# Eight, then twelve slots in the ring of weights, and LayerNorm vectors loaded from SyncE's queue

## The diff under test

`slot_order` lists for every chunk the slot that it uses. Two slots join the ring for chunks 72 and 73; they lie over the last third of QKT and over VB and wait for the end of the attention. Four more join at chunks 156 to 159, in the middle of the first pair's w2 chunks; they lie over XH and XL and wait for the last unit of `ple_gate`. The later pairs use twelve slots in turn. The vectors of the first LayerNorm move to biasB's place, those of the second to WH's and WL's place, and all these loads, with p, the router weights and the table, are issued by SyncE between the weights.

```diff
@@ -38,6 +38,7 @@
 RING = 6
+RING_LOOP = 12
 CW = 2048
 N_KVA, N_Q, N_V, N_G, N_M, N_PLE, N_O = 2, 24, 8, 32, 16, 2, 16
 N_PG = 4 * NP_
@@ -56,13 +57,38 @@
 UPS = 2 * W1C
 K_LOOP = K_PG + PAIR + N_PG
 LOOP_PANELS = 3
-assert N_Q % (4 * LOOP_PANELS) == 0 and 4 * LOOP_PANELS % RING == PAIR % RING == 0
+assert N_Q % (4 * LOOP_PANELS) == 0 and 4 * LOOP_PANELS % RING == PAIR % RING_LOOP == 0
 UNIT = CW // 4
 UBUF = 4
+def slot_order():
+    free = list(range(RING))
+    for k in range(K_LOOP + 2 * PAIR):
+        if k == K_M:
+            free += [6, 7]
+        if k == K_LOOP - 2 * W1C:
+            free += [8, 9, 10, 11]
+        free.append(free[k])
+    return free
+SLOT_OF = slot_order()
+FIRST_ATTENTION_FREE = RING + K_M
+FIRST_GATE_FREE = RING + 2 + K_LOOP - 2 * W1C
+assert SLOT_OF[FIRST_ATTENTION_FREE] == 6 and SLOT_OF[FIRST_GATE_FREE] == 8
+assert all(SLOT_OF[K_LOOP + c] == SLOT_OF[K_LOOP + c + RING_LOOP] for c in range(PAIR))
+def landing(k):
+    return 16 * SLOT_OF[:k + 1].count(SLOT_OF[k])
 def first_at(u):
@@ -113,13 +139,18 @@
         def sem(name):
             return ctx.enter_context(nc.semaphore(name))
+        def sb_pair(name, shape, dt, other):
+            a = sb(name, shape, dt)
+            return a, nc.alloc_sbuf_tensor_at(name + "_too", shape, other, offset=nc.sbuf_base - 4 * int(np.prod(shape[1:])))
         ring = sb("ring", [P, RING, CW])
         X = sb("X", [P, TT, D])
-        XH = sb("XH", [P, KT, SEQ], F32R)
-        XL = sb("XL", [P, KT, SEQ], F32R)
-        WH = sb("WH", [P, UBUF, UNIT], F32R)
-        WL = sb("WL", [P, UBUF, UNIT], F32R)
+        XH, XH32 = sb_pair("XH", [P, KT, SEQ], F32R, F32)
+        XL, XL32 = sb_pair("XL", [P, KT, SEQ], F32R, F32)
+        WH, WH32 = sb_pair("WH", [P, UBUF, UNIT], F32R, F32)
+        WL, WL32 = sb_pair("WL", [P, UBUF, UNIT], F32R, F32)
         biasB = sb("biasB", [P, HB, SEQ])
         QKT = sb("QKT", [P, 24, SEQ])
         KA = sb("KA", [P, KVA, SEQ])
@@ -160,9 +191,10 @@
         vecB = gates[0:HB, 0, 0:2, :].rearrange("h a b -> h (a b)")[:, 0:VEC]
         slots = VA[:, 0, 0:SLOTS]
         pnat = S[:, 0, :, :]
-        g1 = VB[:, :, :].rearrange("q t d -> q (t d)")
-        b1 = QKT[:, 16:24, :].rearrange("q a b -> q (a b)")
-        g2, b2 = g1, b1
+        g1 = biasB[:, 0:8, :].rearrange("q h k -> q (h k)")
+        b1 = biasB[:, 8:16, :].rearrange("q h k -> q (h k)")
+        g2 = WH32[:, :, :].rearrange("q a b -> q (a b)")
+        b2 = WL32[:, :, :].rearrange("q a b -> q (a b)")
         rt = gates[:, 1, 8, :]
         sig = gates[:, 1, 9:13, :].rearrange("q a b -> q (a b)").rearrange("q (t n) -> q t n", t=TT)
         XG = gates[:, 0, 0:8, :].rearrange("q a b -> q (a b)").rearrange("q (k s) -> q k s", k=KT)
@@ -192,7 +224,7 @@
         scratch = nc.dram_tensor("bias_vectors", [HA + HB, VEC], F32, kind="Internal").ap()
-        weights_in = [sem(f"weights_in{s}") for s in range(RING)]
+        weights_in = [sem(f"weights_in{s}") for s in range(RING_LOOP)]
         weights_used = sem("weights_used")
         wh_ready, wl_ready = sem("wh_ready"), sem("wl_ready")
         units_used = sem("units_used")
@@ -255,8 +287,15 @@
         H_Y, H_M, H_P, H_X1 = 8, 12, 16, 17
+        def wide(a):
+            return a.rearrange("q a b -> q (a b)")
+        slot_at = [ring[:, s, :] for s in range(RING)]
+        slot_at += [wide(QKT[:, 16:24, :]), wide(VB[:, :, :])]
+        slot_at += [wide(XH32[:, 0:8, :]), wide(XH32[:, 8:16, :]), wide(XL32[:, 0:8, :]), wide(XL32[:, 8:16, :])]
         def slot(k):
-            return ring[:, k % RING, :]
+            return slot_at[SLOT_OF[k]]
         def slot_kn(k, n):
             return slot(k).rearrange("q (k n) -> q k n", n=n)
@@ -264,20 +303,31 @@
         @block.sync
         def _(sp):
+            consumed = [(wl_ready, 4 * (k + 1)) for k in range(K_MOE)]
+            for u in range(UPS):
+                consumed += [(weights_used, 2 * u + 1), (weights_used, 2 * u + 2)]
+                if u >= PG_AHEAD:
+                    consumed.append((wl_ready, 4 * (K_PG + u + 1)))
+            consumed += [(weights_used, 2 * UPS + c + 1) for c in range(2 * W1C)]
+            attention_done = (y_ready, 32)
+            gates_done = (units_used, 4 * (K_PG + N_PG))
+            released = [None] * RING + consumed[:K_M] + [attention_done] * 2
+            released += consumed[K_M:K_LOOP - 2 * W1C] + [gates_done] * 4 + consumed[K_LOOP - 2 * W1C:]
             def load(k, src, width):
-                if k >= RING:
-                    last, count = released[k - RING]
-                    sp.wait_ge(last, count)
-                sp.dma_start(slot_kn(k, width), src).then_inc(weights_in[k % RING], 16)
-            released = [(wl_ready, 4 * (k + 1)) for k in range(K_MOE)]
-            for u in range(UPS):
-                released += [(weights_used, 2 * u + 1), (weights_used, 2 * u + 2)]
-                if u >= PG_AHEAD:
-                    released.append((wl_ready, 4 * (K_PG + u + 1)))
-            released += [(weights_used, 2 * UPS + c + 1) for c in range(2 * W1C)]
+                if released[k] is not None:
+                    sp.wait_ge(*released[k])
+                sp.dma_start(slot_kn(k, width), src).then_inc(weights_in[SLOT_OF[k]], 16)
+                if k == FIRST_ATTENTION_FREE + 1:
+                    sp.dma_start(g1, ln1_g.partition_broadcast(P).rearrange("p a d -> p (a d)")).then_inc(ln_in, 16)
+                    sp.dma_start(b1, ln1_b.partition_broadcast(P).rearrange("p a d -> p (a d)")).then_inc(ln_in, 16)
+                    sp.dma_start(pnat, p[0, 0].rearrange("(t q) c -> q t c", q=P)).then_inc(p_in, 16)
+                    sp.dma_start(WR, w_router.rearrange("(k p) e -> p k e", p=P)).then_inc(p_in, 16)
+                    sp.dma_start(slots, square[:, 3 * P:]).then_inc(p_in, 16)
+                if k == FIRST_GATE_FREE + 3:
+                    sp.dma_start(g2, ln2_g.partition_broadcast(P).rearrange("p a d -> p (a d)")).then_inc(ln2_in, 16)
+                    sp.dma_start(b2, ln2_b.partition_broadcast(P).rearrange("p a d -> p (a d)")).then_inc(ln2_in, 16)
             def rows(w, k0, nk, c0, width):
@@ -342,8 +392,8 @@
                 for c in range(PAIR):
                     src, width = expert_chunk(pair, c)
-                    sp.wait_ge(weights_used, i * PAIR + (PAIR + c - RING + 1))
-                    sp.dma_start(slot_kn(K_LOOP + c, width), src).then_inc(weights_in[(K_LOOP + c) % RING], 16)
+                    sp.wait_ge(weights_used, i * PAIR + (PAIR + c - RING_LOOP + 1))
+                    sp.dma_start(slot_kn(K_LOOP + c, width), src).then_inc(weights_in[SLOT_OF[K_LOOP + c]], 16)
             with sp.Fori(0, NPAIR - 1) as i:
                 pair_loads(i + 1, i)
@@ -415,8 +465,8 @@
                 n = 4 * d + q
                 more = 4 * LOOP_PANELS
                 if q == 0:
-                    count = 16 * (k // RING + 1)
-                    act.wait_ge(weights_in[k % RING], count if body is None else body * (16 * more // RING) + count)
+                    count = landing(k)
+                    act.wait_ge(weights_in[SLOT_OF[k]], count if body is None else body * (16 * more // RING) + count)
                 if n >= UBUF:
                     act.wait_ge(units_used, n - UBUF + 1 if body is None else body * (4 * more) + (n - UBUF + 1))
                 act.copy(WH[:, n % UBUF, :], slot(k)[:, UNIT * q:UNIT * q + UNIT]).then_inc(wh_ready, 1)
@@ -509,13 +559,6 @@
             for g in range(2, 4):
                 operand_hi(QKT, g)
-            act.dma_start(g1, ln1_g.partition_broadcast(P).rearrange("p a d -> p (a d)")).then_inc(ln_in, 16)
-            act.dma_start(b1, ln1_b.partition_broadcast(P).rearrange("p a d -> p (a d)")).then_inc(ln_in, 16)
-            act.dma_start(pnat, p[0, 0].rearrange("(t q) c -> q t c", q=P)).then_inc(p_in, 16)
-            act.dma_start(WR, w_router.rearrange("(k p) e -> p k e", p=P)).then_inc(p_in, 16)
-            act.dma_start(slots, square[:, 3 * P:]).then_inc(p_in, 16)
             act.wait_ge(ev_dve, P_M)
             act.wait_ge(ev_act, P_M)
             for n in range(2 * NP_):
@@ -580,8 +623,6 @@
             split_chunk(K_PG)
             act.wait_ge(x1_pool, 2)
             act.wait_ge(x1_dve, 2)
-            act.dma_start(g2, ln2_g.partition_broadcast(P).rearrange("p a d -> p (a d)")).then_inc(ln2_in, 16)
-            act.dma_start(b2, ln2_b.partition_broadcast(P).rearrange("p a d -> p (a d)")).then_inc(ln2_in, 16)
             act.wait_ge(rmax_ready, 1)
@@ -657,9 +698,9 @@
         @block.tensor
         def _(pe):
-            def arrived(k, more=0):
-                pe.wait_ge(weights_in[k % RING], more * 16 + 16 * (k // RING + 1))
+            def arrived(k):
+                pe.wait_ge(weights_in[SLOT_OF[k]], landing(k))
             def bank_pair(n):
                 return PS[:, 2 * (n % 2):2 * (n % 2) + 2, :]
@@ -924,7 +965,7 @@
                 if it is FIRST:
                     arrived(k)
                 else:
```

(2 more changed lines are left out.)

## The computation

```python
h = x @ w_in[i]                                   # 2048 x 8448
qa, ka, va, qb, kb, vb, ga, gb = jnp.split(h, SPLITS, axis=-1)
ya = band_attention(qa, ka, va, WIN_PREV, bias_a, attn_sinks[i])
yb = band_attention(qb, kb, vb, BAND_PREV, bias_b, None)
merged = jax.nn.sigmoid(ga) * (ya @ w_pa[i]) + jax.nn.sigmoid(gb) * (yb @ w_pb[i])
x = layer_norm(ALPHA * x + merged @ w_o[i], ln1_g[i], ln1_b[i])
combine = grouped_top2_combine(x, w_router, b_router)
for e in range(16):                               # w1, w3: 2048 x 1024, w2: 1024 x 2048
    he = jax.nn.silu(x @ w1[i, e]) * (x @ w3[i, e])
    moe = moe + combine[:, e:e + 1] * (he @ w2[i, e])
ple = jax.nn.sigmoid(x @ w_ple_gate[i]) * (p[i] @ w_ple[i])
x = layer_norm(ALPHA * x + moe + ple, ln2_g[i], ln2_b[i])
```

## Where the time went without the edit

| what | value |
|---|---|
| time, median of 3 runs (lowest, highest) | 1797.27 us (1795.73, 1798.31) |
| span of the profiled execution, which is timed by that span alone | 1794.5 us |
| TensorE matmul busy | 1586.5 us, 88% of the span |
| VectorE, ScalarE, GpSimd busy | 565.5, 437.9, 86.2 us |
| moved by DMA | 540.54 MB, mean 301 GB/s |
| chain that ended last | PE 62%, DMA 30%, DVE 4% |

### Its profile

How to read it: one execution, slowest core, us unless ns; L and a number is a source line. 1 busy time by engine, 2 the same in 40 slices (tenths; PEclk the granted TensorE clock), 3 DMA queues, 4 the chain that set the end, 5 groups by cost and what they waited for, 6 DMA issues and landing times.

```text
span 1794.5 us, 22460 instructions
## 1 busy us (share of the span) xinstructions
PE 1586.5 (88%) x8954; PEld 998.5 (56%) x8954; DVE 565.5 (32%) x982; ACT 437.9 (24%) x785; POOL 86.2 (5%) x83
## 2 busy tenths in 40 slices
PE   7999999999899989999888888878878878888884
PEld 7999899999898866556223223224224233232241
DVE  4555566655566674343001001101100100010014
ACT  4444455555455453332000000000000000000001
POOL 1100032222000010000000000000000000000001
PEclk9999999999899999999999999999999999999998
DMA  9755644544555535998998999999999999999993
GB/s 319 251 180 178 190 149 146 190 142 141 174 188 179 196 121 220 342 339 314 385 409 353 414 410 371 412 410 384 409 413 381 410 415 378 410 371 408 409 381 157
DMA packets 156697, 540.54 MB, mean 301 GB/s; under 512 B 11296, under 2 KB 14048, under 8 KB 139488
## 3 DMA queue, kind: packets, MB, share of 16 engines
q1 hardware_dynamic: 152000, 528.73, 77.0%
q10 hardware_dynamic: 3488, 6.78, 1.1%
q0 software_dynamic: 1152, 4.24, 0.7%
HBM read 537.58 MB, written 2.15 MB: 301 GB/s over the span
## 4 chain that ended last, share of the span: by engine, by line
PE 62%; DMA 30%; DVE 4%; issue 2%; SPq 1%; ACT 1%; ACTq 0%; POOL 0%; DVEq 0%
DMA ring<-in_w 30%; PE PS L686 23%; PE PS L938 12%; PE PS L699 12%; PE PS L951 7%; PE PS L913 4%; SPq L346 1%; PE PS L759 1%; PE PS L780 1%; PE PS L770 1%; PE PS L725 1%; PE PS L961 1%; PE PS L847 0%; ACTq L516 0%; DVE WL L1042 0%
## 5 line engine op out<-in xcount | busy, mean ns | idle before, releaser
L938 PE MATMUL PS<-ring,gates 128*64 128x512 f32 x2048 | 467.5, 597 | 105.1 <-DMA ring<-in_w 105.1
L1042 DVE TENSOR_TENSOR WL<-ring,WH 128x512 fp32r<-128x512 f32 x464 | 322.0, 702 | 309.8 <-ACT WH L422 305.9
L938 PEld LDWEIGHTS PS<-ring,gates 128*64 128x64 f32 x2048 | 158.6, 136 | 402.8 <-issue 402.7
L422 ACT CAST WH<-ring 128x512 fp32r<-128x512 f32 x464 | 284.2, 620 | 350.0 <-PE PS L686 181.1
L686 PE MATMUL PS<-XH,WH 128*128 128x256 f32 x1152 | 332.1, 288 | 6.1 <-DVE WL L1042 4.5
L686 PE MATMUL PS<-XL,WH 128*128 128x256 f32 x1152 | 328.2, 285 | 0.0
L686 PE MATMUL PS<-XH,WL 128*128 128x256 f32 x1152 | 328.0, 285 | 0.0
L951 PE MATMUL PS<-ring,gates 128*64 128x512 f32 x1024 | 235.0, 606 | 43.1 <-DMA ring<-in_w 34.5
L686 PEld LDWEIGHTS PS<-XH,WH 128*128 128x128 f32 x1152 | 223.2, 194 | 12.0 <-DVE WL L1042 7.3
L686 PEld LDWEIGHTS PS<-XL,WH 128*128 128x128 f32 x1152 | 223.5, 194 | 0.0
L686 PEld LDWEIGHTS PS<-XH,WL 128*128 128x128 f32 x1152 | 223.3, 194 | 0.0
(11 more groups left out here) (174 smaller groups left out, 940.1 us busy)
## 6 DMA issues: line engine op xcount, KB each, us to landing
ring<-in_w SPq DMA_DIRECT2D x384, 1024.0 KB, 9.0
ring<-in_w_in SPq DMA_DIRECT2D x66, 1024.0 KB, 5.2
ring<-in_w_o SPq DMA_DIRECT2D x16, 1024.0 KB, 5.0
ring<-in_w_ple_gate SPq DMA_DIRECT2D x16, 1024.0 KB, 9.4
ring<-in_w_pa SPq DMA_DIRECT2D x8, 1024.0 KB, 5.0
ring<-in_w_pb SPq DMA_DIRECT2D x8, 1024.0 KB, 5.0
X<-in_x SPq DMA_DIRECT2D x4, 512.0 KB, 6.0
X<-bias_vectors POOLq DMA_DIRECT2D x2, 1024.0 KB, 9.0
```

Of the source, the lines that this page charges most:

```text
L422: act.copy(WH[:, n % UBUF, :], slot(k)[:, UNIT * q:UNIT * q + UNIT]).then_inc(wh_ready, 1)
L938: mm = pe.matmul(PS[SLOTS * e:SLOTS * e + SLOTS, (B_H1, B_H3)[m] + f, :], XG[:, 2 * c + q, SLOTS * e:SLOTS * e + SLOTS], slot_kn(k, FF)[:, ...
L1042: dve.tensor_tensor(WL[:, n % UBUF, :], slot(k)[:, UNIT * q:UNIT * q + UNIT], WH[:, n % UBUF, :].bitcast(F32), ALU.subtract).then_inc(wl_r ...
```

## Measured

The kernel now needs 2.4% less time.

The changed kernel takes 1753.59 us (1751.28 to 1755.59), the kernel before 1796.79 us beside it: 43.2 us less, a ratio of 0.9756 with a 95% interval of 0.9744 to 0.9768. The profiled execution took 1752.07 us and spans 1749.9 us, 44.6 us less than the span before.

A forecast was written before the change was run, and what follows sets the result against it. From the end of the first expert pair, weight transfers were taken to set the time. The terms 29 + 7 + 5 - 5 + 4.5 = 40.5 us gave 1756.8 us, predicted as 1757 us, range 1746 to 1770 us.

The forecast's parts named there:

- The reason given: Turn of each expert pair: TensorE frees no slots for 7.3 us, six slots run dry, twelve should cover it.
- One step of the reasoning: Turn of a pair: six slots of 1 MB hold some 15 us of transfers; SyncE's longest slot wait was 10.0 us.
- the main term: Expert pairs: 126.2 us each becomes 121.9 us, so 4.3 us from each of seven, less about 1 us: 29 us.
- The deduction at the end: End of the kernel: about 1 us taken off the 30 us, because TensorE must catch up there.
- the stall behind the last gate unit: 840 to 860 us: shortfall of 9.4 us, 7 counted as gain, because the four late slots open only then.
- two slots more of head start: First pair, where TensorE is full: the extra two slots put 2 MB more ahead, 5 us gained.
- 5 us back for the second LayerNorm's vectors: Saturated stage: 2 MB of vectors move there from a stretch with DMA idle, 5 us lost.
- the 4.5 us of the forecast: After the attention: SyncE takes over loads whose issuing costs ScalarE's queue 5.8 us on the chain; 4.5 us counted.
- The way to a slower kernel: After the attention and saturated stage: blocked SyncE queue, 3% lower rate costing over 25 us, turn uncovered; about 1815 us; slower 0.03.

## Looking back

### Why the prediction was right

It said 1757 us, between 1746 and 1770, and 1753.59 us were measured: 40.5 us less were forecast and 43.2 us came.

**The main cause.** The reason given was that with six slots the weight transfers run dry at the turn of each expert pair, while TensorE transposes the hidden layer and gathers tokens for 7.3 us and frees no slot, and that twelve slots bridge this. The runs bear it out: the main cause of the 43.2 us is the filled gap at the turns, 32.2 of the 44.6 us by which the span got shorter. With the moved loads alone and six slots to the end, the kernel took 1797.67 us, no different from before (ratio 0.9999, interval 0.9989 to 1.0008). With eight slots throughout it took 1765.7 us, with twelve 1753.59 us. An expert pair takes 126.2 us with six slots, 122.5 with eight and 121.7 with twelve. In slices of 1 us the turn shows six slices at or below 188 GB/s with six slots, three with eight and none with twelve, and between the turns the rate is 413 GB/s before and 412 after. So it is a gap that was filled, and not a faster stream.

The Trainium skill, "DMA: Bandwidth & Descriptors", section "Where 436 GB/s comes from", gives two limits: about 435 GB/s for the ports into SBUF, and about 358 GB/s per core from HBM, which is a stack's 716 GB/s divided by its two cores. By the second the stage would have had no gap to fill, as its mean from 860 to 1690 us was 399 GB/s already. In these traces, with one core at work, the rate lies above that share and below the first limit: the mean there is 413 GB/s after.

One step of the reasoning did not carry the forecast. Six slots were said to hold some 15 us of transfers, and the longest wait for a slot was 10.0 us; by these two numbers alone there would be no gap. The trace shows the reason for it: at the turn at 1098.97 us only 2.66 MB were still moved in the 10 us without a new load; by estimate from this, three of the six slots held weights that had already landed. The forecast did not need this step, as its 4.3 us per pair is the measured length of a pair less the time of its 50.3 MB at 413 GB/s.

**The size of the main term.** Forecast were 4.3 us for each of seven pairs, less 1 us for catching up at the end: 29 us. The traces give 27.0 us in six pairs and 5.2 us behind the last gather, 32.2 us. The deduction at the end was not needed, and this term was 3 us short, most of what the forecast missed.

**The end of the first pair.** Forecast: 7 us for the stall behind the last gate unit (`ple_gate`), 5 us for two slots more of head start, 5 us back for the second LayerNorm's vectors, together 7 us. Measured: 9.2 us between the gather that ends the first pair and the next one (119.5 us against 128.7). The three parts by themselves: with the two early slots and without the four late ones that stretch is as long as before, 128.7 us, so the four late slots are worth 9.2 us there, and the forecast's 7 us was too small. Loading these vectors costs 5.7 us by the traces (7.2 us by the times when the load is left out). The two early slots are worth 4.3 us by the traces when all six open late instead, and 1.4 us by the times, which overlap; so the 5 us for them was somewhat too large.

**Behind the attention.** Forecast: 4.5 us, from 5.8 us that ScalarE's queue was said to spend on issuing the loads; these are its last issue alone, the five together run from 454.51 to 462.26 us. From the start of the last stretch of attention to the output projection the kernel after needs 7.2 us less, so this term was too small at its place. The windows of the kernel before (first line) and after (second) give start and end, length, TensorE's busy time with its matmuls, that of weight loads, VectorE, ScalarE and GpSimd, then granted clock, DMA share and GB/s:

```profile
443.66:561.83 118.17, 110.01 (x861) 107.74 (x861) 72.62 (x97) 60.83 (x96) 2.33 (x2) 0.96 0.54 182
445.57:556.56 110.99, 107.35 (x861) 105.14 (x861) 72.72 (x97) 61.05 (x96) 2.33 (x2) 0.98 0.62 212
```

TensorE's idle time falls from 8.2 to 3.6 us, and this is the 4.5 us of the forecast: in the kernel before TensorE stood 4.5 us in one wait for split weights. The other 2.7 us are busy time, for the same 861 matmuls. Behind that wait the granted clock was 0.50 from 466 to 470 us (the lower of its two levels, 1.2 GHz) and 0.81 from 470 to 474 us; in the kernel after it was 0.61 from 456 to 460 us and 1.00 from 460 to 480 us. The forecast counted the wait and left out the slower clock behind it.

At the end of the first pair 3.2 us of the 7.2 are left. The profiled execution of the kernel after began 1.9 us slower. Another 2.1 us went between the output projection and that gather; 0.9 of them are in the first gather itself, which took 9.94 us instead of 9.02, and no run took the rest apart.

**The parts do not add.** With the moved loads alone nothing is won (1797.67 us), as 5 us won up to the end of the first pair are given back mostly (3.9 us) at its turn, where the second LayerNorm's vectors now pass. With the slots, but the first LayerNorm's loads, p, the router weights and the table on ScalarE, the kernel took 1766.73 us, 13.1 us slower than with both, as ScalarE then stands in one issue for 11.83 us and TensorE waits 11.2 us for it. The prediction added the two parts as if they were independent; that this did no harm is luck, as they were changed together.

**The way to a slower kernel** (broadcasts of the LayerNorm vectors that block SyncE's queue, a rate 3% lower with more in flight, turns uncovered) did not come: SyncE does stand 11.51 us in one issue behind the attention, but TensorE waits for no weight there, and the rate stayed.

### What to carry to other kernels

Where transfers bind, look at the DMA's rate in slices of a microsecond around each change of phase, not only at the mean: a mean DMA share of 0.99 hid a gap that cost 4.5 us in every 126. The time that all slots hold is not the measure, as six held some 15 us of transfers and still ran dry in a wait of 10 us. What helped to size the ring here is the gap itself, in units of one slot's transfer (2.5 us for 1 MB at 413 GB/s): the first two slots gave 3.7 of the 4.5 us per turn, the next four the rest and 9 us at the end of the first pair. Whatever else is loaded should pass before the stage that the transfers bind: 2 MB inside it cost 5.7 us. Here they went there because the memory for them opens only late. And where an engine that feeds TensorE also issues loads, look at how long each issue holds it: moving five issues off ScalarE was worth 13.1 us with the added slots.

### What the runs showed of the hardware

An issue can hold the issuing engine for far longer than the others. Behind the attention four loads took 0.34 to 1.2 us each to issue (the vectors of the first LayerNorm, 1 MB each, p and the router weights), and the fifth, a table of 32 KB, took 5.80 us on ScalarE before the change and 11.83 us there with 2 MB more asked for at the same moment; on SyncE it took 11.51 us with these 2 MB and 7.89 us with six slots, without them. In all of these but the 11.83 us it ended within about half a microsecond of the landing of the second vector; there it ended some 5 us later. What it waits for was not isolated.

The Trainium skill, "DMA: Bandwidth & Descriptors", section "Issuing engines are not separate DMA queues", says that issuing from several engines saves only the time of issuing, usually small beside the transfer. That the transfers share the same engines agrees with the traces: from 446 to 482 us no slice of 0.9 us moves more than 439 GB/s where both engines issue, and none more than 471 where SyncE alone does. That the time is small does not hold here: the issue of the 32 KB held ScalarE for 11.83 us, and where the issues stood was worth 13.1 us.

Two loads of 64 columns, 256 bytes a row, pulled the rate down to 62 to 239 GB/s for five slices of 0.9 us, though they carry one thirty-second of the bytes of the full loads. Without them the rate there was 400 GB/s and more.
